# Value pages and decay scores earlier in the order, two high halves and a ring of seven

**Profile.** One profiled execution on the slowest core, in us unless ns is written; L12 is line 12 of the kernel. 1 busy time (PEld: TensorE's weight loads), 2 busy tenths in 40 slices (PEclk: granted clock), 3 DMA queues, 4 the chain that ended last, 5 costly groups with the idle time before them and its releaser, 6 DMA issues.

```text
span 812.6 us, 8241 instructions; the slowest of 8 cores (800.9 to 812.6 us)
## 1 busy us (share of the span) xinstructions
PE 620.1 (76%) x3569; PEld 312.8 (38%) x3569; DVE 194.7 (24%) x322; ACT 145.0 (18%) x220; POOL 52.7 (6%) x50
## 2 busy tenths in 40 slices
PE   1899999999989775989998666666666666566662
PEld 0666786898835332567732111111111111111110
DVE  3423598945222142246010000000000000000003
ACT  5413342422120242034120000000000000000002
POOL 1100234220121000000000000000000000000000
PEclk9899999999999995999899999999999999999997
DMA  8999999894686999899999999999999999999990
GB/s 250 316 332 339 335 325 315 302 227 142 208 284 196 329 342 334 291 332 344 345 327 342 345 345 348 326 342 347 344 334 338 346 341 339 328 345 344 348 335 24
DMA packets 38333, 251.44 MB, mean 309 GB/s; under 512 B 4653, under 2 KB 4797, under 8 KB 10454
## 3 DMA queue, kind: packets, MB, share of 16 engines
q1 hardware_dynamic: 32634, 230.70, 83.9%
q0 software_dynamic: 5376, 19.95, 7.9%
q10 hardware_dynamic: 288, 0.27, 0.1%
HBM read 249.62 MB, written 1.28 MB: 309 GB/s over the span
## 4 chain that ended last, share of the span: by engine, by line
DMA 57%; PE 36%; DVE 3%; ACT 1%; issue 1%; SPq 1%; POOL 0%; ACTq 0%; DVEq 0%
DMA raw<-weights_dram 55%; PE bank L1168 7%; PE bank L1169 6%; PE bank L1170 6%; PE bank L1138 4%; PE bank L1147 2%; PE bank L1153 2%; DMA late_pages<-vc_dram,idx 2%; DVE lo L780 1%; PE bank L1384 1%; PE bank L1214 1%; ACT whi L533 1%; DVE x_tok L888 1%; PE bank L1181 1%; SPq L415 1%
## 5 line engine op out<-in xcount | busy, mean ns | idle before, releaser
L1147 PE MATMUL bank<-raw,xa 128*34 128x512 f32 x704 | 169.0, 609 | 80.6 <-DMA raw<-weights_dram 80.6
L1153 PE MATMUL bank<-raw,hid_t 128*34 128x512 f32 x352 | 85.5, 609 | 46.5 <-DMA raw<-weights_dram 46.5
L1147 PEld LDWEIGHTS bank<-raw,xa 128*34 128x34 f32 x704 | 37.0, 113 | 203.8 <-DMA raw<-weights_dram 140.7
L1168 PE MATMUL bank<-xh,whi 128*128 128x258 f32 x320 | 96.3, 301 | 11.4 <-DVE lo L780 11.4
L1170 PE MATMUL bank<-xh,lo 128*128 128x258 f32 x320 | 93.6, 292 | 0.0
L1169 PE MATMUL bank<-xl,whi 128*128 128x258 f32 x320 | 93.5, 292 | 0.0
L780 DVE TENSOR_TENSOR lo<-raw,whi 128x2048 fp32r<-128x2048 f32 x28 | 64.1, 2288 | 50.4 <-ACT whi L533 50.4
L533 ACT ACTIVATE whi<-raw 128x2048 fp32r<-128x2048 f32 x28 | 53.5, 1912 | 106.3 <-DMA raw<-weights_dram 91.2
L1168 PEld LDWEIGHTS bank<-xh,whi 128*128 128x128 f32 x320 | 64.1, 200 | 19.5 <-DVE lo L780 13.8
L1101 DVE SCALAR_TENSOR_TENSOR hid<-bank,tk,gate 34x512 f32<-34x512 f32 x11 | 8.3, 752 | 244.3 <-ACT gate L747 244.3
L1169 PEld LDWEIGHTS bank<-xl,whi 128*128 128x128 f32 x320 | 64.2, 200 | 0.1
(11 more groups left out here) (281 smaller groups left out, 521.8 us busy)
## 6 DMA issues: line engine op xcount, KB each, us to landing
raw<-weights_dram SPq DMA_DIRECT2D x212, 1024.0 KB, 32.0
x_raw<-x_fm_dram SPq DMA_DIRECT2D x4, 516.0 KB, 9.9
raw<-x_tm_dram SPq DMA_DIRECT2D x2, 1024.0 KB, 6.3
cc<-cc_dram SPq DMA_DIRECT2D x1, 1161.0 KB, 12.1
mem_more<-mem_fm_dram POOLq DMA_DIRECT2D x1, 1024.0 KB, 12.0
mem_raw<-mem_fm_dram POOLq DMA_DIRECT2D x1, 1024.0 KB, 11.2
s<-s_dram SPq DMA_DIRECT2D x1, 512.0 KB, 13.6
o_sts_dram<-s POOLq DMA_DIRECT2D x1, 512.0 KB, 9.9
```

The source lines that it names most:

```text
L1147: last = mm(out[HALVES[t], :], xa[:, 2 * i + j, :], raw[:, 512 * b:512 * b + 512], start=i == 0 and j == 0, stop=i == 7 and j == 1)
L1153: last = mm(wide(banks, n), stationary, raws[slot_of(w)][:, 512 * n:512 * n + 512], start=first, stop=final)
L1168: mm(out, whi[:, hs, cols], th[:, b, 0:n], start=b == 0, stop=False)
```

**Timings so far.**

- time, median of 3 runs: 815.61 us (815.4 to 816.44)
- the profiled execution's own time: 814.5 us
- its span on the slowest core: 812.6 us
- PE busy: 620.1 us (76%)
- DVE busy: 194.7 us (24%)
- ACT busy: 145.0 us (18%)
- HBM read: 249.62 MB
- moved over the span: 309 GB/s
- chain that ended last: DMA 57%, PE 36%, DVE 3%

**Computes.**

```python
h = rmsnorm(x, g_mix)
fq, fk, fv, ff, gq, gk, gv, gr, gg = split(h @ w_in)
o_fox = fox(fq, fk, fv, log_sigmoid(ff + b_f), paged keys, values, forget values)
o_gla = gla(gq, gk, gv, log_sigmoid(gg @ w_g2 + b_g) / 16, state)
x += concat(o_fox, rmsnorm(o_gla) * silu(gr)) @ w_out
mk, mv = rmsnorm(mem) @ w_k, rmsnorm(mem) @ w_v
x += softmax(rmsnorm(x) @ w_q @ mk.T) @ mv @ w_o
h = rmsnorm(x, g_ffn)
x += (silu(h @ w_gate) * (h @ w_up)) @ w_down
y = rmsnorm(x, g_final)
```

**Modification.** The two last qr items and the first xt item now stand among the v panels, the steps of the decay scores and of the value pages are earlier, and the turning and weighing of the xt items is staggered with them. There are two buffers of high halves and seven slots in the ring. The join that waits for the last turn of the weighted tokens (`yt_ps` 6) moves from gv 4 to gv 7, and the one in the place of the pages from out 8 to out 4. `z` is in two parts, in the places of the key pages and of `qr_tok`; the first half of the memory tokens is loaded into the place of `whi`, and it is asked for ahead of the second half. Some PSUM banks differ.

```diff
@@ -49,8 +49,8 @@
 EPS = 1e-6
 SCALE = float(P) ** -0.5
 ITEM = 2048
-SLOTS = 6
-HIS = 3
+SLOTS = 7
+HIS = 2
 LEAD = 2
...
@@ -69,7 +69,8 @@
     out.append(panels[6])
     for n in range(5):
         out += [("qr", 12 + n), panels[7 + n]]
-    out += some("qr", 17, 18) + some("v", 0, 8) + some("qr", 18, 20) + some("xt", 0, 2) + some("gv", 0, 8)
+    out += [("qr", 17), ("v", 0), ("qr", 18), ("v", 1), ("qr", 19)] + some("v", 2, 6)
+    out += [("xt", 0), ("v", 6), ("v", 7), ("xt", 1)] + some("gv", 0, 8)
     out += some("out", 0, 8) + some("mk", 0, 2) + some("out", 8, 16) + some("mk", 2, 4)
     return out + some("xq", 0, 4) + some("mv", 0, 4) + some("xo", 0, 4) + some("gu", 0, 8 * FC) + some("dn", 0, FB)
...
@@ -84,21 +85,21 @@
 TURNS = [POS[p] + (1 if p[0] == "mv" else 2) for p in VALUE_PANELS[:-1]]
-SUM_STEPS, EXP_STEPS, DECAY_STEPS, SCORE_STEPS, WEIGHT_STEPS = (29, 31, 33, 36), (30, 32, 35, 37), (31, 35, 36, 37), (34, 35, 36, 38), (35, 36, 37, 39)
+SUM_STEPS, EXP_STEPS, DECAY_STEPS, SCORE_STEPS, WEIGHT_STEPS = (29, 31, 33, 35), (30, 32, 34, 36), (31, 33, 35, 36), (32, 34, 35, 36), (33, 35, 36, 37)
 GV_ITEMS = [(0, 0), (1, 0), (0, 1), (1, 1), (2, 0), (3, 0), (2, 1), (3, 1)]
-XT0, GV0_ = POS["xt", 0], POS["gv", 0]
+XT0, XT1, GV0_, V_END = POS["xt", 0], POS["xt", 1], POS["gv", 0], POS["v", H - 1] + 1
 ROWS, SHARE = 49, 16
 OUT0, XQ0, MV0, XO0, GU0, DN0 = POS["out", 0], POS["xq", 0], POS["mv", 0], POS["xo", 0], POS["gu", 0], POS["dn", 0]
-KEY_STEPS, VALUE_STEPS = [17 + 13 * j // PAGES for j in range(PAGES)], (35, 36, 37, 39, 40, 41, 43, 45)
-MEM_STEPS = (OUT0, OUT0 + 1, OUT0 + 2, OUT0 + 3)
-JOINS = {POS["gv", 4]: (SLOTS + 1, (("yt_ps", 6),)), POS["out", 8]: (SLOTS, (("x_split", 6), ("mem_sq", 2))),
+KEY_STEPS, VALUE_STEPS = [17 + 13 * j // PAGES for j in range(PAGES)], range(32, 32 + PAGES // 2)
+MEM_STEPS = range(OUT0 - 3, OUT0 + 1)
+JOINS = {POS["gv", 7]: (SLOTS + 1, (("yt_ps", 6),)), POS["out", 4]: (SLOTS, (("w_used", POS["gv", 5] + 1),)),
          POS["out", 9]: (SLOTS + 2, (("stp_out", 16), ("ogt_ps", 1))), POS["out", 10]: (SLOTS + 4, (("s_dec", GH),)),
          POS["out", 14]: (SLOTS + 3, (("states_out", 16), ("gla_own", 1))), GU0 + 7: (SLOTS + 5, (("w_used", XO0),)),
          GU0 + 8: (SLOTS + 6, (("w_used", XO0),)), GU0 + 9: (SLOTS + 7, (("w_used", XO0),)),
...
@@ -228,10 +229,9 @@
     RING = place(SLOTS * ITEM * 4)
     PG0, GV0 = place(2 * H * P * 4), place(2 * GH * DV * 4)
-    pages, mem_raw = tile("pages", PG0, 2, H * P), tile("mem_raw", PG0, 2, C // 4, MEM)
+    pages = tile("pages", PG0, 2, H * P)
     WHI0 = place(HIS * ITEM * 4)
-    whi, z = tile("whi", WHI0, HIS, ITEM, dt=f32r), tile("z", WHI0, C, GH * ROWS)
-    z4 = z.rearrange("p b (h r) -> p b h r", h=GH)
+    whi, mem_raw = tile("whi", WHI0, HIS, ITEM, dt=f32r), tile("mem_raw", WHI0, 2, C // 4, MEM)
     X0 = place(2 * C * T * 4)
     xh, xl = tile("xh", X0, C, T, dt=f32r), tile("xl", X0 + C * T * 4, C, T, dt=f32r)
...
@@ -257,6 +257,8 @@
     TK0 = place(2560 * 4)
     qr_tok = tile("qr_tok", TK0, 2560, parts=O)
     qb, late_pages, v_heads = tile("qb", TK0, H * P), tile("late_pages", TK0, 2, H * P), tile("v_heads", TK0 + 2 * H * P * 4, 4, P)
+    z_parts = [tile(f"z{q}", off, C // 2, GH * ROWS) for q, off in enumerate((PG0, TK0))]
+    z4 = [part.rearrange("p b (h r) -> p b h r", h=GH) for part in z_parts]
     xq_tmp, y_tmp = tile("xq_tmp", TK0, 512, parts=O), tile("y_tmp", TK0, 4, 512, parts=O)
     q_tok, sq_junk = tile("q_tok", TK0 + 8192, 512, parts=O), tile("sq_junk", TK0 + 8192, 512, parts=O)
     gate = tile("gate", TK0, 2, 512, parts=O)
...
@@ -497,8 +499,8 @@
             pool.wait_ge(S("v_kept"), H)
             pool.dma_start(io["o_v"], flat(v_own[:, 0:H, :])).then_inc(S("stored"), 16)
-            for i in (1, 0):
-                pool.wait_ge(S("fox_o" if i else "vp_used"), 1 if i else PAGES // 2)
+            for i in range(2):
+                pool.wait_ge(S("fox_o" if i else "w_used"), 1 if i else V_END)
                 pool.dma_start(flat((mem_more if i else mem_raw).rearrange("p a c t -> p a (c t)")), io["mem_fm"][:, ITEM * i:ITEM * (i + 1)]
                                ).then_inc(S(f"mem_in{i}"), 16)
             pool.wait_ge(S("gv_sum"), GH)
...
@@ -527,7 +529,7 @@
                 p = PANEL_OF[w]
                 act.wait_ge(S(arrival(w)[0]), arrival(w)[1])
                 if ORDER[w] == ("mk", 0):
-                    act.wait_ge(S("w_used"), OUT0)
+                    act.wait_ge(S("x_split"), 6)
                 elif p >= HIS:
                     act.wait_ge(S("w_used"), PANELS[p - HIS] + 1)
                 act.activation(whi[:, p % HIS, :], raws[slot_of(w)], copy).then_inc(S("w_hi"), 1)
...
@@ -679,23 +681,23 @@
                     for h in range(GH):
                         ins = act.activation(s0[:, h, :], s0[:, h, :], copy, scale=dg[:, 2, h:h + 1])
                     ins.then_inc(S("s0_dec"), 1)
-                elif w == 35:
-                    softmax(0)
-                elif w == 34:
+                elif w == 32:
                     act.wait_ge(S("s_sub"), 1)
                     act.activation(prob[:, 0:PAGES, :], s_raw, ACT.Exp)
                     act.activation(w_new, w_new, ACT.Exp).then_inc(S("p_ready"), 1)
-                elif w == 40:
-                    take_pt(0, bank[5])
+                    softmax(0)
                 elif w == 38:
+                    take_pt(0, bank[2])
+                elif w == 34:
                     softmax_scale(0)
                 elif w == 44:
+                    act.wait_ge(S("z"), 1)
                     act.wait_ge(S("fox_o"), 1)
                     act.activation(xa[:, 0:H, 0:OWN], bank[2][:, 0:NP_].rearrange("p (a b) -> p a b", a=H), copy).then_inc(S("fox_own"), 1)
                 if w in EXP_STEPS:
                     head_decay(EXP_STEPS.index(w))
-                if w in (XT0, XT0 + 1):
-                    take_weighted(w - XT0)
+                if w in (XT0, XT1):
+                    take_weighted((XT0, XT1).index(w))
                 for h in range(GH):
                     if w == GV0_ + GV_ITEMS.index((h, 1)):
                         gv_low(h)
...
@@ -987,37 +989,35 @@
                     for j in range(PAGES):
                         if KEY_STEPS[j] == w:
                             key_page(j)
-                if w == 34:
-                    dve.wait_ge(S("qr_done"), 4)
-                    softmax_max(0, bank[7], True)
-                elif w == 37:
+                if w == 33:
                     softmax_sum(0)
                 elif w == 29:
                     dve.wait_ge(S("kp_used"), PAGES)
                     tt(sq_in, q_fm[:, 0:H, DEC], kT[:, :, NP_], ALU.mult)
                     ch.link(tt(s_raw, s_raw, tail.rearrange("p h j -> p j h"), ALU.add))
                     dve.tensor_reduce(pm, s_raw.rearrange("p j h -> p h j"), AX.X, ALU.max).then_inc(S("pm"), 1)
-                elif w == 31:
+                elif w == 30:
                     dve.wait_ge(S("pm_ps"), 1)
                     ch.link(dve.tensor_reduce(mrow[0:H, 0:1], bank[4][0:H, 0:P], AX.X, ALU.max))
                     ts(mdiag[0:H, :], ident[0:H, 0:H], mrow[0:H, 0:1], None, ALU.mult).then_inc(S("mdiag"), 1)
-                elif w == 33:
+                elif w == 31:
                     dve.wait_ge(S("mb_ps"), 1)
                     ch.link(dve.tensor_copy(s_new, bank[4][:, 384:384 + H]))
                     ch.link(tt(m_all, bank[4][:, P:P + H], s_new, ALU.max))
                     tt(s_raw, s_raw, row(m_all).broadcast_to([P, PAGES, H]), ALU.subtract)
                     tt(w_new, s_new, m_all, ALU.subtract).then_inc(S("s_sub"), 1)
-                elif w == 38:
+                    dve.wait_ge(S("qr_done"), 4)
+                    softmax_max(0, bank[7], True)
+                elif w == 34:
                     dve.wait_ge(S("p_ready"), 1)
                     dve.tensor_reduce(l_part, prob[:, 0:PAGES, :].rearrange("p j h -> p h j"), AX.X, ALU.add).then_inc(S("l_part"), 1)
-                elif w == 46:
+                elif w == 41:
                     dve.wait_ge(S("vp_used"), PAGES // 2)
                     dve.wait_ge(S("q_ps"), 5)
                     tt(v_heads, bank[7][:, :].rearrange("p (c d) -> p c d", c=4), col(kst[:, K_HEAD:K_HEAD + 4]).broadcast_to([P, 4, P]), ALU.mult
                        ).then_inc(S("v_heads"), 1)
-                elif w == 48:
+                elif w == 44:
                     dve.wait_ge(S("od_ps"), 1)
                     dve.wait_ge(S("v_kept"), H)
                     ch.link(tt(l_all, bank[7][:, 264:264 + H], w_new, ALU.add))
...
@@ -1027,15 +1027,18 @@
                     ch.link(tt(halves(ofd, "b c"), halves(bank[7][:, 256:256 + H], "c b"), halves(ofd, "b c"), ALU.add))
                     pair = lambda ap: col(ap).broadcast_to([P, H, 2])
                     tt(xa[:, 0:H, DEC:O], pair(ofd), pair(l_all), ALU.mult).then_inc(S("fox_own"), 1)
-                if w == XT0 - 2:
```

(78 more changed lines are left out.)

**Forecast.** TensorE was taken to bound up to about 230 us, then the weight stream. Gains of 8.7 us (lost transfer time), about 3 (one more megabyte in flight) and some 3 (value pages), 14.7 called 14, gave 801.5 us, range 791 to 813.

**Outcome.** Slower: a run takes 1.9% more time than it did.

| | before | after |
|---|---|---|
| time, median of 4 runs | 816.0 us (815.4 to 816.44) | 834.84 us (827.36 to 840.16) |
| ratio, 95% interval | | 1.0193 (1.0113 to 1.0273) |
| spans of the eight cores | 800.9 to 812.6 us | 821.2 to 837.6 us |

The changed kernel is slower, and its time lies above the range that was given. The medians lie 18.8 us apart, but one run of the changed kernel (840.16 us) was in a slower state with a lower clock on one die, and the ratio, which leaves it out, puts the loss at 1.9%, some 16 us. The rows here are those of core 7, whose mean granted clock was 0.957 (0.902 on core 2, the slowest): its span went from 804.7 to 821.2 us.

The account below looks back on a forecast made before the run.

Parts of the forecast that it names:

- the range that was given: Whole kernel: 791 to 813 us around a predicted 801.5 us, with chance 0.83 of being faster.
- the gain of 14 us that was forecast: Whole kernel: 8.7 us, about 3 us and some 3 us, together 14.7 us, called 14.
- TensorE sets the pace up to about 230 us, and the stream of weights after that: Stretch where the change acts: TensorE bounds first, then the weights, at about 3.0 us per megabyte.
- pauses of the transfers in that stretch: Two windows behind 240 us: lost transfer time of 6.1 and 2.6 us counted back as 8.7 us gained.
- The queue's wait of 25.7 us behind the last turn of the weighted tokens: Weights' queue at gv 4: largest single cause of lost transfer time; the join moves three items later, behind seven slots.
- Value pages were to move into paused stretches: Among the panels: value pages consumed where transfers pause, for some 3 us of gain.
- the outcome named as the other way: Among the panels: late gathers and splits stall TensorE 15 us or more, 819 us; chance of slower 0.10.
- Two high halves instead of three: Consecutive panels: fewer buffers can cost there, but only v 2 to v 5 still stand four in a row.
- The 23.5 us behind the GLA output: Weights' queue at out 14: this stop stays, but TensorE, which waited 9.6 us for raw weights, reaches it earlier.
- The strongest other outcome: Panels: value-page gathers too late, two-buffer splits wait, TensorE stalls 15 us or more, 819 us; chance of slower 0.10.

**Why the prediction was wrong.**

The main cause of the measured outcome: TensorE, which sets the pace of the stretch with the v panels, was made to wait for other engines and for gathers there, and ran at a lower clock behind the longer waits. On a core with an undisturbed clock it waited 13.3 us (3.9 and 2.1 us for decayed keys, 3.8 us for gathered pages, 2.6 us for the scaled blocks z, 0.9 us for the first page weights) where it had waited 3.2 us for the like before. The first item gv started at 266.0 us instead of 245.8. With three of these causes taken out (VectorE makes the decays ahead of the split of a later panel, ScalarE does the last head's exponentials earlier, and the value pages are weighed one step later), and the seven slots, the two high halves and the new order of items kept, the kernel took 826.48 us, 0.9979 (0.9946 to 1.0012) of the kernel before on that chip; without that it took 839.59 us there, 1.0166 (1.0115 to 1.0217).

So the miss has two parts. Some 13 us (839.59 less 826.48) are the waits, with the clock behind them. The other part is the gain of 14 us that was forecast: with those waits out the kernel is level with the one before, and nothing of the gain shows, though waits of 2.3 us for z and of up to 4.3 us for pages were left in it.

Point by point:

- *The prediction said that TensorE sets the pace up to about 230 us, and the stream of weights after that.* Right in kind, but the boundary is later: before the change TensorE waited for no weights between 150 and 260 us on any core. The prediction then counted pauses of the transfers in that stretch as time to be won, 8.7 us of them between 240 and 260 us. They were not: the transfers paused because TensorE had not freed a slot (on the same core 132.9 of the 134.5 us that the weights' queue waited between 150 and 290 us ended with a release by TensorE), and they come back only if TensorE gets through its items sooner. **This is the step that failed first.** After the change the DMA share from 200 to 250 us was 0.44 instead of 0.69.
- *The queue's wait of 25.7 us behind the last turn of the weighted tokens was taken as the largest cause, with 8.7 us to be won.* That was the slowest core; on the core read here it was 21.5 us. It went, to 3.9 us, as forecast, and nothing was won: the queue waited for panels and weighted tokens instead, and in all 141.5 us between 150 and 290 us where it had been 134.5. A wait names the release that came last; behind it the ring was full anyway. Nor did that turn wait long behind late value pages, as the prediction had it: 2.9 us on the slowest core, nothing on this one.
- *Value pages were to move into paused stretches, for some 3 us.* They did move: from 150 to 200 us the DMA share went from 0.70 to 0.87. The price was not in the sum, only in the outcome named as the other way: a pair of pages is asked for when the pair two before it has been weighed, and at the changed steps this came so late that TensorE waited 3.8 us for one pair, 8.8 us at the worst in a run of the new order with the old buffers. GpSimd issued that pair at 175.8 and 177.1 us in the profile, and TensorE went on with it at 191.8 us. The Trainium skill says in "Trainium Kernel Development and Optimization", Key Constraints, that transfers issued from the SP, ACT and POOL queues run on the same 16 DMA engines and interleave. That a gather issued into a busy stream therefore lands later is an inference; the trace agrees with it, with a DMA share of 1.00 between 180 and 190 us on that core and with 14.6 us from issue to landing for the slowest of the gathers into these two buffers, against a median of 7.6 us.
- *Two high halves instead of three (a panel is a weight item that ScalarE and VectorE split into a high and a low half) were said to cost only at consecutive panels, of which only four still stand in a row.* Wrong: seven slots and two high halves alone, on the old order, took 839.49 us, 1.017 (1.0146 to 1.0194) of the kernel before. The panels themselves did not wait for the split between 150 and 290 us on the core read here, in either kernel. What waits is the other work behind the split in VectorE's order: the row maximum and the decays, for which TensorE stood 6.1 and 6.2 us on every core of that run. The Trainium skill calls ScalarE, VectorE and GpSimd strict FIFO ("Perfetto Trace Analysis", Tensor Engine Instruction); the trace agrees: in the changed kernel exponentials done at 191.8 us were used from 209.7 us on, behind a split that started at 206.1 us. When the decays were put ahead of the split, and nothing else was changed, the wait of 3.9 us was gone.
- *The 23.5 us behind the GLA output would stay, and TensorE would wait less for raw weights ahead of it.* Both came true (on the core read here 21.8 us instead of 22.3, and 4.5 us instead of 10.1 at the out items), and neither gained time: the likely reason is that a TensorE that arrives late waits less.
- *The strongest other outcome was named as late gathers and late splits that stall TensorE by 15 us or more, 819 us.* The mechanism is the one that came, with the splits acting through the work behind them; its size was too small, as gv 0 came 20.2 us later, and its chance of 0.10 too low.

The clock makes up much of what the waits alone leave open. On that core the granted clock was 0.50, the lower level of 1.2 GHz, from 190 to 200 us, after the wait of 3.8 us that ended at 191.8, and 0.66 from 210 to 220 us, after the wait of 3.9 us; before the change it was 1.00 in both stretches. The matmuls of the panel behind the first wait started every 0.21 us where those of the panel ahead of it had started every 0.12 us, and the panels behind the two waits took 7.7 and 7.5 us instead of 6.0. An idle gap between bursts of matmuls as the cause of a lower clock is what the Trainium skill gives in "TensorE: Matmul & The Clock Gate", Why this matters for your kernels; the trace agrees, and with the waits taken out the clock of that core from 150 to 250 us was 1.00 again. In the changed kernel a shorter wait of 2.1 us, which ended at 224.8 us, was followed by a clock of 1.00.

Of the 20.2 us by which gv 0 came later some 10 are the waits (13.3 less 3.2), about 8 are an estimate of the slow stretches from the start times (3 for two panels, 2 for the second item of weighted tokens, 3 for scores and pages between), and 2 are two weighings of pages, 1.06 us each, that now stand ahead of gv 0. Seven slots and two high halves on the old order cost 1.7%, the new order with the old buffers 0.9%, and these do not add up to the whole (1.7 to 1.9%): the new order has only one of the two waits behind a split that the old order has with two high halves.

**What to carry to other kernels.**

Before pauses of a transfer queue are counted as time to be won, ask which engine frees the slots: where that engine sets the pace, only its own waits and work count. A buffer taken away from a helper that runs two panels ahead cost nothing in the helper itself here, but it tied everything that stood behind the helper in the same engine's order to the end of the panel: put short work that the pacing engine waits for ahead of it. Price each step that moves closer to its consumer as a chain (gather, exponential, decay) against the work that covers it.

**What the hardware showed beyond that.**

On a core whose clock was otherwise 1.00 among the panels, a wait of 3.8 to 3.9 us of TensorE was followed by panels of 7.5 to 7.7 us instead of 6.0 us, at a granted clock of 0.50 to 0.66 of full speed in the slice behind it: about 1.6 us of panel for each wait, on top of the slower small matmuls between (a weighing of pages took 1.94 us instead of 1.06). Behind the wait of 2.6 us for z the granted clock was 0.57 to 0.58 from 258 to 262 us; behind one of 2.1 us it stayed at 1.00.
